# A decoder layer with 32 experts: pairs of weight transfers from the fourth expert on in place of the sixth

## The chip, the cores and the metric

One core of one Trainium2 chip runs the kernel. The metric is the time of the whole kernel in microseconds (us). Before the change three runs took 1206.84, 1207.43 and 1208.53 us, median 1207.43.

## The reference

One layer over 256 tokens of 1024 features, all in float32. A normed input is projected to eight groups of 1024 columns; a gated short convolution and a causal attention with 16 heads are computed from them, each has an output projection, both are gated, summed and projected once more, and added to the input. Then comes the part that takes three quarters of the time, the routed experts:

```python
logits = (hn @ router_w + router_b)              # 256 tokens x 32 experts
top_val, top_idx = lax.top_k(logits, 4); top_w = softmax(top_val)
gu = xb @ w_gate_up[e] + b_gate_up[e]            # 1024 -> 2048, for the tokens of expert e
gate = jnp.minimum(gu[:, :D_FF], 7.0); up = jnp.clip(gu[:, D_FF:], -7.0, 7.0)
act = (up + 1.0) * (gate * jax.nn.sigmoid(1.702 * gate))
y = act @ w_down[e] + b_down[e]                  # 1024 -> 1024, weighted and added per token
```

A last norm gives the output. Each expert has 8 MB of w_gate_up and 4 MB of w_down, and each byte of them is read once.

## The kernel before, in words

The projections of the mixers come first (up to about 290 us). Then the experts follow one after another, all 32 with up to 64 tokens each. Per expert TensorE multiplies the gathered tokens by w_gate_up (L969), gathers the tokens of the next expert (L911) and flips them (L930 is the bias ahead of it all, L940 the flip), adds the output of the expert before into the sum (L945, L947), flips the activations (L1010) and multiplies by w_down (L1022). VectorE and ScalarE work on the results in between.

**Units and buffers.** The weights come in units of 2 MB, 16 KB per partition: units 0 to 3 of an expert are w_gate_up, 4 and 5 are w_down (`EXPERT_UNITS` is 6). Over all experts, unit i belongs to expert i // 6, counted from 0. There are eleven buffers for units. The first eleven units fill them in order; from then on ten of them are used in turn (`TURN`), and the eleventh, which holds unit 10 alone, is kept for the gain of the last norm. So unit 11 takes the place of unit 0, units 12 to 20 those of 1 to 9, and unit i from 21 on that of unit i - 10. `unit_ahead` returns this earlier unit, `buffer_place` the place, and `BUFFER_ORDER` puts the places into memory so that an even unit and the odd one behind it lie side by side.

**Who issues.** SP's queue issues every weight transfer, in the order of the units. Ahead of each it waits on `unit_used`, which TensorE raises when it is done with a unit. One transfer has a queue on all 16 DMA engines, and the transfers of SP are taken one behind the other. An ordinary transfer (L556, `load_expert_unit`) brings one unit. For an expert in `PAIRED_EXPERTS`, experts 5 to 29, a transfer (L566, `load_pair`) brings two neighbouring units, 4 MB, 32 KB per partition; it is issued when the place of the second of them is free, so it waits for `unit_ahead(i + 1)`. TensorE then waits once for the two (`wait_expert_unit` returns at once for the odd unit). `signals` counts how often the semaphore of a place has been raised: the odd unit of a pair raises none.

The 25 experts 5 to 29 are also those that TensorE's program runs as a loop of five turns with five experts each (`expert_passes`, `PERIOD` is 5, `LOOP_FROM` 5 and `LOOP_TO` 30); the experts before and behind are written out. All other engines have every expert written out.

Of the kernel before, what the change touches and what calls it, by code (L numbers as in the profile page):

```python
# [118 lines left out]
PERIOD = math.lcm(EXPERT_UNITS, TURN) // EXPERT_UNITS  # L119
LOOP_FROM = PERIOD  # L120
LOOP_TO = LOOP_FROM + (EXPERTS - 1 - LOOP_FROM) // PERIOD * PERIOD
PAIRED_EXPERTS = range(LOOP_FROM, LOOP_TO)


def buffer_place(i):
# [9 lines left out]
def leads_pair(i):  # L135

    return i % 2 == 0 and i // EXPERT_UNITS in PAIRED_EXPERTS

# [1487 lines left out]
```

## Time and profile before

| | |
|---|---|
| median of three runs | 1207.43 us |
| the profiled execution | 1206.99 us, its span 1205.2 us |
| TensorE busy | 1172.8 us, 97% of the span |
| DMA engines busy, queue of the weights | 91.3% of 16 engines' span |
| mean over the span | 377 GB/s, 453.88 MB |
| pairs | 75 transfers of 4 MB |
| single units | 40 of 2 MB, and four halves of 1 MB for the last expert |

The span goes from the first to the last instruction of the profiled execution. A transfer's time to landing goes from its issue to the last of its 16 semaphore increments, so it holds the time in which it stands behind earlier transfers.

### The profile page before, as it was taken

Reading aid. Unit: us, or ns where it says so; the run is one execution under the profiler, and the core shown is the slowest. Engines: PE = TensorE matmul, PEld = TensorE weight load, DVE = VectorE, ACT = ScalarE, POOL = GpSimd, SP = SyncE. Lnnn points to the kernel's source line nnn. Section 1 sums busy time; section 2 is a strip of 40 time slices with the busy share of each in tenths; the row PEclk is TensorE's granted clock in tenths of the full one; section 3 lists DMA queues with packets and bytes.
Section 4 is the critical chain, followed back from the end, with each engine's and each line's share of the span. In section 5 each row is a group of like instructions: output and inputs, shape, how many; then the busy total and the mean of one; then the engine's idle time right before and its main releaser. Section 6 shows DMA issues by size and latency. Waiting matters only on the chain.

```text
span 1205.2 us, 14678 instructions
## 1 busy us (share of the span) xinstructions
PE 1172.8 (97%) x6292; PEld 593.7 (49%) x6292; DVE 355.4 (29%) x706; ACT 286.1 (24%) x454; POOL 154.8 (13%) x60
## 2 busy tenths in 40 slices
PE   9999999999999999999999999999999999999996
PEld 9988888786333333333333333334333333333332
DVE  5647932353222222222222222222222222222212
ACT  6855544533111111111111111111111111111112
POOL 4552266763000000000000000000000000000000
PEclk9999999999999999999999999999999999999999
DMA  9965345679999999999999999999999999999996
GB/s 328 298 197 157 114 147 194 235 269 410 426 429 426 404 431 433 434 428 431 431 431 434 431 433 433 427 434 430 432 433 433 432 433 429 430 435 431 428 424 251
DMA packets 55004, 453.88 MB, mean 377 GB/s; under 512 B 5424, under 2 KB 26032, under 8 KB 39728
## 3 DMA queue, kind: packets, MB, share of 16 engines
q1 hardware_dynamic: 54816, 453.02, 91.3%
q8 instruction: 29, 0.48, 0.2%
q10 hardware_dynamic: 144, 0.26, 0.1%
q14 instruction: 15, 0.12, 0.0%
HBM read 452.22 MB, written 1.05 MB: 376 GB/s over the span
## 4 chain that ended last, share of the span: by engine, by line
PE 75%; DMA 16%; DVE 4%; ACT 2%; POOL 1%; issue 1%; DVEq 0%; ACTq 0%; POOLq 0%
PE ps L969 28%; DMA weights<-in_w_gate_up 16%; PE ps L1022 16%; PE ps L781 9%; PE ps L758 8%; PE ps L911 3%; PE ps L945 2%; PE ps L930 2%; PE ps L947 2%; PE ps L940 2%; PE ps L1010 1%; POOL w_lo L653 1%; PE ps L688 1%; ACT area_a L1249 1%; DVE w_lo L1295 1%
## 5 line engine op out<-in xcount | busy, mean ns | idle before, releaser
L969 PE MATMUL ps<-weights,area_a 128*64 128x512 f32 x2048 | 459.3, 596 | 9.1 <-DMA weights<-in_w_gate_up 9.1
L969 PEld LDWEIGHTS ps<-weights,area_a 128*64 128x64 f32 x2048 | 142.7, 137 | 282.8 <-issue 259.8
L1022 PE MATMUL ps<-weights,area_a 128*64 128x512 f32 x1024 | 226.8, 595 | 8.5 <-ACT area_a L1249 6.8
L653 POOL TENSOR_TENSOR w_lo<-ring,w_hi 128x1024 fp32r<-128x1024 f32 x44 | 139.7, 3176 | 128.8 <-ACT w_hi L1090 117.5
L1540 DVE TENSOR_SCALAR area_a<-ps 128x512 f32<-128x512 f32 x32 | 22.1, 692 | 438.0 <-PE ps L969 438.0
L1022 PEld LDWEIGHTS ps<-weights,area_a 128*64 128x64 f32 x1024 | 73.6, 137 | 141.1 <-issue 130.7
L1561 DVE SCALAR_TENSOR_TENSOR y_lo<-ps,small,y_hi 128x512 fp32r<-128x512 f32 x64 | 48.1, 751 | 212.6 <-ACT y_hi L1254 182.6
L1090 ACT CAST w_hi<-ring 128x2048 fp32r<-128x2048 f32 x43 | 82.1, 1909 | 97.7 <-PE ps L781 61.8
L758 PE MATMUL ps<-a_hi,w_hi 128*128 128x256 f32 x320 | 91.8, 287 | 0.8 <-POOL w_lo L653 0.8
L758 PE MATMUL ps<-a_lo,w_hi 128*128 128x256 f32 x320 | 90.5, 283 | 0.0
L758 PE MATMUL ps<-a_hi,w_lo 128*128 128x256 f32 x320 | 90.5, 283 | 0.0
L1295 DVE TENSOR_TENSOR w_lo<-ring,w_hi 128x1024 fp32r<-128x1024 f32 x43 | 59.7, 1388 | 85.0 <-ACT w_hi L1090 84.9
L1238 ACT COPY area_a<-ps 128x512 f32<-128x512 f32 x31 | 18.2, 586 | 279.9 <-PE ps L911 279.9
L1240 ACT ACTIVATE area_a<-area_a 128x512 f32<-128x512 f32 x32 | 20.2, 630 | 211.8 <-DVE area_a L1540 211.8
L758 PEld LDWEIGHTS ps<-a_hi,w_hi 128*128 128x128 f32 x320 | 61.3, 192 | 2.7 <-issue 1.7
L1254 ACT ACTIVATE y_hi<-ps,small 128x512 fp32r<-128x512 f32 x32 | 22.0, 687 | 170.0 <-PE ps L1022 170.0
L758 PEld LDWEIGHTS ps<-a_lo,w_hi 128*128 128x128 f32 x320 | 61.4, 192 | 0.0
L758 PEld LDWEIGHTS ps<-a_hi,w_lo 128*128 128x128 f32 x320 | 61.3, 192 | 0.0
L911 PE MATMUL ps<-n_tok,tab 128*64 128x512 f32 x256 | 60.6, 592 | 0.0
L945 PE MATMUL ps<-y_hi,scat_sb 128*128 128x512 f32 x128 | 53.9, 421 | 0.9 <-ACT y_hi L1256 0.9
L947 PE MATMUL ps<-y_lo,scat_sb 128*128 128x512 f32 x128 | 50.6, 395 | 0.0
L781 PE MATMUL ps<-w_hi,a_hi 128*128 128x512 f32 x128 | 50.0, 391 | 0.2 <-DVE w_lo L1295 0.2
(158 smaller groups left out, 996.7 us busy)
## 6 DMA issues: line engine op xcount, KB each, us to landing
weights<-in_w_gate_up SPq DMA_DIRECT2D x50, 4096.0 KB, 32.4
weights<-in_w_down SPq DMA_DIRECT2D x25, 4096.0 KB, 33.8
weights<-in_w_gate_up SPq DMA_DIRECT2D x27, 2048.0 KB, 12.2
ring<-in_w_in SPq DMA_DIRECT2D x31, 1024.0 KB, 6.5
weights<-in_w_down SPq DMA_DIRECT2D x13, 2048.0 KB, 11.7
ring<-in_w_conv_out SPq DMA_DIRECT2D x4, 1024.0 KB, 5.0
ring<-in_w_attn_out SPq DMA_DIRECT2D x4, 1024.0 KB, 5.0
ring<-in_w_out SPq DMA_DIRECT2D x4, 1024.0 KB, 5.0
```

Source lines behind the costliest of these rows:

```text
L653: pool.tensor_tensor(w_lo[n % AHEAD][:, UNIT // 2:], ring[n % RING][:, UNIT // 2:], w_hi[n % AHEAD][:, UNIT // 2:].bitcast(F32), ALU.subtr ...
L758: mm = pe.matmul(ps[:, bank, m * COLS:(m + 1) * COLS], w_parts[wp][:, k, m * P:(m + 1) * P], x_parts[xp][:, k, :], start=(k + m + wp + xp ...
L781: mm = pe.matmul(ps[:, bank, :], x_parts[xp][:, KH * half + k, t * P:(t + 1) * P], w_parts[wp][:, k, :], start=(half + k + xp + wp == 0), ...
L911: mm = pe.matmul(ps[n * SLOTS:(n + 1) * SLOTS, XG, :], onehot[:, t, :], n_tok[:, t, n * HALF:(n + 1) * HALF], start=(t == 0), stop=(t == T ...
L930: pe.matmul(ps[h * SLOTS:(h + 1) * SLOTS, GATE + b, q * COLS:(q + 1) * COLS], pick[rows, q, :], b_gu[rows, :].rearrange("p (a h c) -> p h ...
L945: pe.matmul(ps[:, 4 + 2 * t + n, :], scat_sb[:, t, :], y_hi[:, n, :], start=False, stop=False, skip_group_check=True)
L947: return pe.matmul(ps[:, 4 + 2 * t + n, :], scat_sb[:, t, :], y_lo[:, n, :], start=False, stop=True, skip_group_check=True)
L969: mm = pe.matmul(ps[h * SLOTS:(h + 1) * SLOTS, GATE + b, :], xg_t[:, 2 * (u % 2) + r2, (u // 2) * SLOTS:(u // 2 + 1) * SLOTS], cols[:, h], ...
L1022: return pe.matmul(ps[h * SLOTS:(h + 1) * SLOTS, Y0 + n, :], act_t[:, r2, v * SLOTS:(v + 1) * SLOTS], buffer_of(it, GU_UNITS + v, turn)[:, ...
L1090: act.copy(w_hi[n % AHEAD][:], ring[n % RING][:]).then_inc(hi_done, 1)
L1295: dve.tensor_tensor(w_lo[n % AHEAD][:, 0:UNIT // 2], ring[n % RING][:, 0:UNIT // 2], w_hi[n % AHEAD][:, 0:UNIT // 2].bitcast(F32), ALU.sub ...
L1561: dve.scalar_tensor_tensor(out=y_lo[:, n, :], in0=ps[:, Y0 + n, :], scalar=w_slot[:, 0:1], in1=y_hi[:, n, :].bitcast(F32), op0=ALU.mult, o ...
```

## The change

Pairs begin with expert 3 in place of expert 5. The units 18 to 29 come in six transfers of 4 MB in place of twelve of 2 MB. TensorE's loop still begins at expert 5.

```diff
@@ -119,7 +119,8 @@
 PERIOD = math.lcm(EXPERT_UNITS, TURN) // EXPERT_UNITS
 LOOP_FROM = PERIOD
 LOOP_TO = LOOP_FROM + (EXPERTS - 1 - LOOP_FROM) // PERIOD * PERIOD
-PAIRED_EXPERTS = range(LOOP_FROM, LOOP_TO)
+PAIRED_FROM = 3
+PAIRED_EXPERTS = range(PAIRED_FROM, LOOP_TO)
```

The condition that SP waits for, for pairs and for single units, is not edited:

```python
if leads_pair(i):
    sp.wait_ge(unit_used, N_MIX + unit_ahead(i + 1) + 1)
    load_pair(it, e, u)
    continue
if u % 2 and leads_pair(i - 1):
    continue
sp.wait_ge(unit_used, N_MIX + unit_ahead(i) + 1)
```

## Rows read from the trace of the kernel before

**Rows 1.** The page: engines' busy time, the instructions' queue, two kinds of weight transfers.
```profile
PE 1172.8 (97%) x6292; PEld 593.7 (49%) x6292; DVE 355.4 (29%) x706; ACT 286.1 (24%) x454; POOL 154.8 (13%) x60
...
q8 instruction: 29, 0.48, 0.2%
...
weights<-in_w_gate_up SPq DMA_DIRECT2D x50, 4096.0 KB, 32.4
...
weights<-in_w_gate_up SPq DMA_DIRECT2D x27, 2048.0 KB, 12.2
```
**Rows 2.** Chain of waits in order of time: start us, length us, engine, line.
```profile
353.06 7.02 PE ps L969 x32
...
380.81 7.02 PE ps L969 x32
...
844.04 7.11 PE ps L1022 x32
851.17 37.84 DMA weights<-in_w_gate_up
...
1082.10 40.03 DMA weights<-in_w_gate_up
1122.18 3.65 PE ps L969 x16
```
**Rows 3.** TensorE's waits from 820 to 1150 us: total, times, longest.
```profile
PE ps L969 <- DMA weights<-in_w_gate_up: 9.1, 16, 0.9
```
**Rows 4.** Timeline of SP's issues: start of the first, us to the last's end.
```profile
332.36 20.02 SPq L556 DMA_DIRECT2D weights<-in_w_gate_up  x4
356.68 3.76 SPq L556 DMA_DIRECT2D weights<-in_w_down  x2
365.26 14.87 SPq L556 DMA_DIRECT2D weights<-in_w_gate_up  x4
384.44 3.76 SPq L556 DMA_DIRECT2D weights<-in_w_down  x2
```
**Rows 5.** Stretches of the run: engines' busy time, clock, share of DMA, GB/s.
```profile
303.00:341.70 38.70, 37.55 (x191) 13.46 (x187) 6.97 (x16) 6.32 (x10) 0.00 (x0) 1.00 1.01 428
397.30:415.00 17.70, 17.41 (x94) 7.45 (x96) 5.14 (x13) 2.60 (x5) 0.00 (x0) 1.00 0.99 393
550.00:1030.00 480.00, 470.47 (x2358) 179.79 (x2356) 103.68 (x238) 65.01 (x119) 0.00 (x0) 1.00 1.00 432
252.50:256.30 3.80, 3.80 (x23) 3.24 (x22) 0.80 (x1) 0.73 (x1) 3.05 (x1) 1.00 0.00 0
```
**Rows 6.** Single transfers by line: when issued, and below it their time to landing.
```profile
L556 SPq DMA_DIRECT2D weights<-in_w_gate_up x1: 328/328/328, 255.6 to 255.6; - x1
...
DMA to landing us min/median/max: 7.2/7.2/7.2
...
L556 SPq DMA_DIRECT2D weights<-in_w_down x1: 328/328/328, 328.9 to 328.9; - x1
...
DMA to landing us min/median/max: 12.8/12.8/12.8
...
L556 SPq DMA_DIRECT2D weights<-in_w_gate_up x1: 328/328/328, 337.5 to 337.5; - x1
...
L556 SPq DMA_DIRECT2D weights<-in_w_down x1: 328/328/328, 387.9 to 387.9; - x1
...
DMA to landing us min/median/max: 13.1/13.1/13.1
...
L566 SPq DMA_DIRECT2D weights<-in_w_gate_up x1: 328/328/328, 397.3 to 397.3; - x1
...
DMA to landing us min/median/max: 13.8/13.8/13.8
...
L566 SPq DMA_DIRECT2D weights<-in_w_gate_up x1: 328/328/328, 407.6 to 407.6; - x1
...
DMA to landing us min/median/max: 14.9/14.9/14.9
...
L566 SPq DMA_DIRECT2D weights<-in_w_down x1: 328/328/328, 415.6 to 415.6; - x1
...
DMA to landing us min/median/max: 16.6/16.6/16.6
```

## The prediction

> **What bounds the kernel now.** I read the page's engine shares first: TensorE is busy for 97% of the span, so at first sight nothing that a transfer does can matter [rows 1]. The chain of waits corrects this. From expert 3 at 380.81 us up to 844.04 us it holds TensorE work only, but from 851.17 us on its long links are weight transfers, each some 40 us from issue to landing; the last is issued at 1082.10 and lands at 1122.1, and the third unit of expert 29 starts at 1122.18 [rows 2]. The waits of TensorE in that stretch say the same with small numbers: 16 waits of 9.1 us in all, only for landings [rows 3]. So the kernel has two halves. In the first the DMA works ahead of TensorE, which takes its own time per expert (from 353.06 to 380.81 us, 27.7 us, the same links of two neighbouring experts [rows 2]). One expert's weights are six units of 2,097,152 bytes, 12.58 MB, and at 432 GB/s [rows 5] that is 29.1 us. The DMA is thus 1.4 us slower per expert, its lead is eaten up, and from 851 us on TensorE waits for it. The end is the DMA's: any time that the 16 DMA engines lose between the first expert and the last comes out at the end once, however much slack TensorE had at that moment. The question is only what the stream of weights loses or gains around the changed experts.
>
> I number the 2 MB units from expert 0: unit i belongs to expert i/6, so experts 3 and 4 are units 18 to 29. "Lead" is the time from a transfer's issue to the landing of the one queued before it: what the engines still have to do.
>
> **The change part by part.**
>
> Issue times. A single unit i waits until unit i-10 is used. A pair waits for the second of its two: pair 18/19 for unit 8, pair 20/21 for unit 11 (place 0 was filled by unit 11, since buffer 10 drops out of the turn), pair 22/23 for 13, then 15, 17, 19. These moments are in the trace, as SP issued a single at each of them: four from 332.36 (units 18 to 21, the last at 332.36 + 20.02 - 0.33 = 352.05), two from 356.68 (the second at 360.1), four from 365.26 (the last at 379.8), two from 384.44 (the second at 387.9) [rows 4]. Unit 19 was issued at 337.5, on unit 8 [rows 6]. TensorE does not wait for weights there, so the moments stay where they are. Twelve transfers become six; SP's queue holds nothing else there, and TensorE loses six waits that cost nothing (semaphores already up).
>
> Rate (a gain). 2.097 MB at the 428 GB/s of the singles is 4.90 us; 4.194 MB at the 432 of the pairs is 9.71, or 4.855 per unit [rows 5]. In fact the twelve singles took more: unit 17 lands at 328.9 + 12.8 = 341.7, unit 29 at 387.9 + 13.1 = 401.0 [rows 6], 59.3 us; six pairs are 58.3. Gain: 1.0 us, of which 0.5 is stray delay that I charge again below.
>
> The start of the pairs (a gain, as it moves). In the kernel before, pair 30/31 is issued at 397.3 with a lead of 3.7 and lands at 411.1: 0.4 over 9.7. Pair 32/33 is issued at 407.6 with a lead of 3.5 and lands at 422.5: 1.7 over. Pair 34/35 is issued at 415.6 with 6.9 and lands at 432.2: nothing over [rows 6]. The DMA ran at 393 GB/s in 397.3 to 415 [rows 5]; 17.7 us x 39/432 is 1.6 us. So the switch costs 2.1 us now, and a lead under 4 us is too short. These two will find leads of 5 us and more (below): gain 2.1.
>
> Pair 18/19 (a loss). Issued at 337.5, on unit 17's landing of 341.7: a lead of 4.2. The rows nearest are 3.7 (0.4 lost) and 6.9 (none), and 3.5 (1.7 lost) is the far bound; I take 0.3, bounds 0 and 1.7. It lands at 351.7.
>
> Pair 20/21 (the loss that decides). Before, unit 20 was issued on its own in between, on unit 9. Now nothing is issued between 337.5 and 352.05, and the queue is empty at 351.7: the engines go idle, and have to be started again. How long a pair takes on an empty queue no row shows. From below: a single on an empty queue (nothing moved in 252.5 to 256.3, issue inside it [rows 5]) lands after 7.2 us [rows 6], 2.3 more than its 4.9; a pair would then take 12.0, landing at 364.1. From above: pair 32/33 landed 14.9 after its issue, 5.2 over its own 9.7 [rows 6]; the same here is 367.0. I take 12.9, nearer to the empty-queue row since nothing stands in the way, plus something for the doubled row: 364.9. Against 351.7 + 9.7 that is 3.5 us lost.
>
> The Trainium skill ("DMA: Bandwidth & Descriptors", section "Anatomy of one DMA") gives a fixed cost of about 2.0 us plus bytes/436 GB/s per transfer, fitted on GpSimd's path; for this pair that makes 11.6 us, and the sum would be 1.3 us lower. The trace has 7.2 for a single where the fit gives 6.8.
>
> The later pairs. 22/23 is issued at 360.1 with a lead of 4.8, 26/27 at 379.8 with 384.3 - 379.8 = 4.5, 28/29 with 6, pair 30/31 at 397.3 on 403.7 with 6.4, 32/33 with 5.8. The shortest, 4.5, lies between rows that lost 0.4 and nothing; I take nothing, bounds 0 and 0.4. Seven pairs from 20/21's landing to that of 34/35 are 68.0 us: 432.9.
>
> Stray delay. The queue for instructions moves 29 packets with 0.2% of 16 x 1205 us, 1.3 us each [rows 1], and a packet is on one of the 16 engines and holds up that one. A transfer lands with its slowest engine. Before, some engines were late already, and another's delay hid behind theirs. After the idle stretch all start level, and the first fetch shows in full: 1.2 us, bounds 0.3 and 1.7. Pair 34/35 lands at 434.1.
>
> The sum. 434.1 - 432.2 = +1.9 us. By terms: 0.3 + 3.5 + 1.2 added, 1.0 + 2.1 removed. From there both streams are the same transfers back to back, with a lead that only grows. Is there cover? Units 18 to 21 are needed from 380.81 on, and land before 365: TensorE does not stop. But this hides nothing, as the wait for the DMA after 851 is what ends last; it comes 1.9 us more late. Profiled, 1205.2 of span and 1.8 around it are 1207.0; with 1.9, 1208.9. The median of the runs stands 0.4 above the profiled one: **1209.3 us**.
>
> **The rivals.**
>
> A. The restart is as dear as the dear pair: 20/21 lands at 367.0, or 26/27 loses too. For it: every pair so far with a lead under 4 us lost more than a single would. Against: pair 32/33 met running transfers, this one idle engines. 2.1 more, up to 3: +4.0, 1211.4.
>
> B. Faster: the hole is cheap. The start on an empty queue takes 12.0 and levels the engines, so that the late ones give back their delay instead of gathering one. Then 364.1 + 68.0 is 432.1 less up to 1.3 for the slowest engine, -0.1 to -1.4: 1206.4 at its middle. It decides from the point at which 20/21's landing plus stray delay lies below 364.2. For it: levelling is certain if all go idle. Against: the fetches go on afterwards, and 364.1 is the floor.
>
> C. No change: TensorE's 97% is the bound after all and the shift dies in its slack, 1207.4. For it: the long stretch of the chain without a transfer. Against: 16 waits after 820 us [rows 3], the last 1122.1, with nothing behind it that has slack for 1.9 us.
>
> D. Each transfer pays its start-up in the queue too. By the rows 7.2 - 4.9 = 2.3 us, six times: -13.8, 1193.6. The Trainium skill's fixed 2.0 us in the section above would give -12 by this reading. Against: singles behind one another move 428 GB/s [rows 5], 4.90 us each; there is no room for 2.3.
>
> E. The change does not take: experts 3 and 4 still come as singles, 1207.4.
>
> **How the numbers follow.** Forecast 0.58, A 0.22, B 0.09, C 0.07, D 0.02, E 0.02. The forecast's own range is +0.6 to +3.3. The bounds of the unknown costs are +0.2 (364.1 and 0.3) and +4.9 (367.0, 1.7 and 0.4). The range for 8 in 10 leaves out D, most of B and the end of A: 1206.9 to 1211.4. What a measurement of this kernel can tell from no change is about 0.2%, 2.4 us; the forecast lies 0.5 inside it. Slower by more: three tenths of the forecast and nearly all of A, 0.38. Faster by more: D and a rest of B, 0.05. Within: 0.57.
>
> **What would show it.** SP's issues: pairs at 337.5, 352.05, 360.1, one before 379.8, then 379.8 and 387.9; on the page 54 and 27 pairs in place of 50 [rows 1] and 25. The step on 20/21: its time to landing 12.0 to 15, mine 12.9, and 0 GB/s for some 2 us around 352 to 354. The start of the pairs: no dip in 397.3 to 415, and landing times of some 16 us for the pairs issued at 397.3 and 407.6. The sum: 34/35 lands at 434.1. If it lands later but the end does not move, C is right; if the end moves by something other than this shift, the bound after 851 is not what I say.

## The result, and the profile after

The changed kernel takes 1210.42 us, median of 13 runs (1209.82 to 1212.12), against 1207.31 us for the kernel before in 13 runs (1206.12 to 1208.53). The ratio is 1.0028 with a 95% interval of 1.0020 to 1.0035: **3.1 us slower by the medians**, where +1.9 was forecast. That is inside the stated range, and beyond the 0.2% (2.4 us) that was to divide "slower" from "within": the side that had been given 0.38, not the 0.57.

The changed kernel was profiled twice. In the first of the two executions everything ahead of the experts ended 1.4 us later (span 1210.2 us); the second (span 1208.6 us) issues unit 17 at 329.0 us, as the kernel before does, so its moments can be laid beside [rows 2 to 6] without a shift. Its page:

```profile
span 1208.6 us, 14672 instructions
...
q8 instruction: 29, 0.48, 0.2%
...
weights<-in_w_gate_up SPq DMA_DIRECT2D x54, 4096.0 KB, 34.2
weights<-in_w_down SPq DMA_DIRECT2D x27, 4096.0 KB, 35.5
weights<-in_w_gate_up SPq DMA_DIRECT2D x19, 2048.0 KB, 12.7
```

Its chain of waits in order of time, start and length in us:

```profile
852.16 40.05 DMA weights<-in_w_gate_up
...
1085.53 40.03 DMA weights<-in_w_gate_up
1125.61 3.65 PE ps L970 x16
```

The change did take: 54 and 27 pairs. The chain has the same form as [rows 2], only later: the landing that expert 29 waits for comes at 1125.56 in place of 1122.13, and what follows it is the same work. So 3.4 us of these two executions' difference stand in the stream of weights, all of it ahead of this point. TensorE's waits for landings between 780 and 1150 us, against the 9.1 us and 16 waits of [rows 3], show the same in small:

```profile
PE ps L970 <- DMA weights<-in_w_gate_up: 11.9, 21, 0.9
```

Where does the stream lose them? The same execution, SP's issues in time (against [rows 4]):

```profile
337.58 14.87 SPq L567 DMA_DIRECT2D weights<-in_w_gate_up  x2
360.18 0.33 SPq L567 DMA_DIRECT2D weights<-in_w_down  x1
```

Six of its transfers by line, each with its time to landing (against [rows 6]):

```profile
L567 SPq DMA_DIRECT2D weights<-in_w_gate_up x1: 328/328/328, 337.6 to 337.6; - x1
...
DMA to landing us min/median/max: 14.0/14.0/14.0
...
L567 SPq DMA_DIRECT2D weights<-in_w_gate_up x1: 328/328/328, 352.1 to 352.1; - x1
...
DMA to landing us min/median/max: 12.4/12.4/12.4
...
L567 SPq DMA_DIRECT2D weights<-in_w_down x1: 328/328/328, 360.2 to 360.2; - x1
...
DMA to landing us min/median/max: 15.7/15.7/15.7
...
L567 SPq DMA_DIRECT2D weights<-in_w_gate_up x1: 328/328/328, 397.4 to 397.4; - x1
...
DMA to landing us min/median/max: 17.3/17.3/17.3
...
L567 SPq DMA_DIRECT2D weights<-in_w_gate_up x1: 327/327/327, 407.6 to 407.6; - x1
...
DMA to landing us min/median/max: 16.8/16.8/16.8
...
L567 SPq DMA_DIRECT2D weights<-in_w_down x1: 328/328/328, 415.7 to 415.7; - x1
...
DMA to landing us min/median/max: 18.4/18.4/18.4
```

Two stretches, with the rate in GB/s in the last column (against [rows 5]):

```profile
351.00:354.50 3.50, 3.50 (x30) 1.32 (x28) 2.33 (x6) 0.84 (x2) 0.00 (x0) 1.00 0.53 150
...
397.30:415.00 17.70, 17.41 (x94) 7.50 (x94) 5.20 (x13) 2.61 (x5) 0.00 (x0) 1.00 1.02 441
```

Between 337.6 and 352.1 SP issues nothing. The pair before lands at 351.6, so the queue is empty at 352.1: in 351 to 354.5 the engines move 150 GB/s. The pair then needs 12.4 us. The next, issued at 360.2, lands at 375.9, 11.4 behind it, where a pair takes 9.7. The old gap at the start of the pairs is gone, 441 GB/s in place of 393. Pair 34/35 lands at 415.7 + 18.4 = 434.1, in place of 432.2: here the stream is 1.9 us late. The rest of the 3.4, some 1.5, comes behind this point, where both kernels issue the same transfers.

**A second quantity.** A transfer has landed when its 16 increments are there, one from each DMA engine. The Trainium skill ("DMA: Bandwidth & Descriptors", section "Why a DMA increments its semaphore by 16 and not by 1") says that the engines finish independently and that the semaphore counts them; here the first and the last increment of one transfer lie 1.8 us apart at unit 19 and 4.0 at unit 179 in the changed kernel's second execution (2.7 and 3.3 in the two of the kernel before), so the trace agrees. The table separates the two: the mean of the 16 increments, and the last one, which TensorE waits for. Times are counted from the issue of unit 17, so that a late start of the experts drops out; "lag" is last less mean.

```
                 unit 35                unit 99   unit 179 (last pair)
kernel           mean    last    lag    lag       mean    last    lag    median, us
before           101.7   103.3   1.6    1.3       801.8   802.9   1.1    1207.3
before, again    101.2   102.4   1.2    0.7       801.4   803.2   1.7    1207.7
changed          103.5   104.7   1.2    2.0       803.7   806.4   2.7    1210.4
changed, again   103.5   105.1   1.6    2.6       803.7   806.3   2.6    1210.4
late_singles     103.8   105.0   1.2    2.1       804.0   806.5   2.5    1210.7
late20           103.7   105.0   1.3    2.1       804.0   806.7   2.7    1210.8
from2            103.6   105.2   1.6    2.6       803.9   806.4   2.6    1210.3
split20          103.1   104.9   1.8    1.7       803.3   804.8   1.5    1209.7
from4            102.3   104.3   2.0    1.4       802.4   804.1   1.7    1208.6
late30           110.1   111.4   1.3    1.0       810.3   812.4   2.1    1216.3
from5u           101.0   102.4   1.4    2.0       801.7   804.5   2.9    1209.9
from6u           100.0   101.0   1.0    1.8       800.7   803.1   2.4    1208.4
from10u          100.0   101.0   1.0    2.7       801.5   804.0   2.5    1209.5
from6loop        100.1   101.3   1.2    1.7       800.3   802.8   2.5    1206.5
```

The kernel before and the changed one: in the mean 2.0 us apart at unit 35 (103.5 against 101.2 and 101.7, averaged), and 2.1 at unit 179. In the lag they are level at unit 35, and 1.2 apart at unit 179. Together 3.3, against 3.1 by the medians.

### The profile page after: what moved, and what is told of

Same layout as the page of the kernel before. It is cut to its first block, busy times and chain, and to the rows that moved or that the text cites. A ratio compares the mean times of both kernels' runs of the same rounds, so it can differ in the third digit from the quotient of the medians.

```text
span 1210.2 us, 14672 instructions
## 1 busy us (share of the span) xinstructions
PE 1172.9 (97%) x6292; PEld 592.9 (49%) x6292; DVE 357.0 (30%) x706; ACT 286.3 (24%) x454; POOL 154.0 (13%) x60
## 4 chain that ended last, share of the span: by engine, by line
PE 71%; DMA 21%; DVE 4%; ACT 2%; POOL 1%; issue 1%; SPq 1%; DVEq 0%; ACTq 0%
PE ps L970 26%; DMA weights<-in_w_gate_up 20%; PE ps L1023 15%; PE ps L782 9%; PE ps L759 7%; PE ps L912 3%; PE ps L946 2%; PE ps L948 2%; PE ps L931 2%; PE ps L941 1%; PE ps L1011 1%; DMA ring<-in_w_in 1%; DVE w_lo L1296 1%; ACT area_a L1250 1%; POOL w_lo L654 1%
```

## The experiments

Theory 1: the loss is the hole at 342 to 352, where pair 20/21 waits for unit 11. Its rivals: something that each pair costs, by size or number. Theory 2, from the changed kernel's first profile: the part behind pair 34/35 is the slowest engine's lag.

**The changed kernel again.**

> The changed kernel once more, to see how much of its loss comes back in another execution. Theory 1 (idle DMA engines): pair 20/21 is again issued on an empty queue, lands about 12.4 us after its issue, and pair 34/35 stands 1 to 2 us later than in the kernel before, counted from the issue of the single unit 17. Theory 2 (slowest engine): the part of the loss behind pair 34/35, which was 2.0 us in the first profile, comes from instruction fetches that happen to fall on the engine that is slowest already; it is then as large again only if the fetches fall on the same engines in each execution. Time 1210.4 by both.

1210.40 us, ratio 1.0026 (1.0016 to 1.0036). Its rows are those shown above. The lag at unit 179 is 2.7 in the first execution and 2.6 in this one. The part of the loss behind pair 34/35, 2.0 us in the first, is 1.5 in this one.

**Only the moment, not the size.** Kernel before, units of 2 MB:

```diff
-sp.wait_ge(unit_used, N_MIX + unit_ahead(i) + 1)
+late = i % 2 == 0 and e in (3, 4)
+sp.wait_ge(unit_used, N_MIX + unit_ahead(i + 1 if late else i) + 1)
```

> The kernel before, with units of 2 MB throughout experts 3 and 4, but the even unit waits for what a pair would wait for; only the moment of issue is that of the changed kernel. Theory 1: units 18 and 19 are issued at 337.5, nothing until 352.05, the queue runs empty, 20 lands 7.2 us after and 21 4.9 later at 364.2; pair 34/35 at 432.5 to 433.5: +0.3 to +1.3 in the stream, and what the slowest engine adds as in the changed kernel, so +1 to +3, 1208.3 to 1210.3. Rival (the 32 KB rows cost, not the wait): no change, 1207.3.

1210.74 us, ratio 1.0030 (1.0019 to 1.0041). The whole loss is there without one 4 MB transfer more; it is 0.4 above the range that was expected (up to 1210.3). The rival "rows of 32 KB" is out as its cause.

**Only unit 20's wait.**

```diff
-sp.wait_ge(unit_used, N_MIX + unit_ahead(i) + 1)
+sp.wait_ge(unit_used, N_MIX + unit_ahead(i + 1 if i == 20 else i) + 1)
```

> The kernel before, with one wait changed: the single unit 20 waits for unit 11 in place of unit 9. Unit 18, 19 and 22 to 29 as before, pairs from expert 5. Theory 1: this one wait is the change's whole loss. Units 18 and 19 land at 346.6 and 351.5, the queue is empty until 352.05, 20 and 21 land at 359.3 and 364.2, and the rest follows: 1210.4 to 1210.7, as the kernel whose even units in experts 3 and 4 all wait. Rival (the waits of the other pairs share the loss): less than +2, under 1209.3.

1210.78 us, ratio 1.0030 (1.0018 to 1.0043). One wait, one unit of 2 MB issued 10 us later, costs all of it. Its timeline of SP's issues:

```profile
332.19 20.49 SPq L556 DMA_DIRECT2D weights<-in_w_gate_up  x4
356.51 3.76 SPq L556 DMA_DIRECT2D weights<-in_w_down  x2
```

And the rate, last column, in the stretch in which the kernel before streams without a gap:

```profile
352.00:354.50 2.50, 2.50 (x24) 0.96 (x19) 1.71 (x5) 0.58 (x1) 0.00 (x0) 1.00 0.72 203
```

**More pairs.** `PAIRED_FROM = 2`:

> Pairs begin with expert 2 (unit 12): three pairs more than the changed kernel. Theory 1: pairs 12/13 and 14/15 are issued with leads of 2.3 and 1.3 and lose about 3 us between them, but pair 20/21 waits for unit 11 at 352.05 in either kernel and lands 12.4 after; what was lost ahead of it is swallowed by that wait. So the same time as the changed kernel within 0.5 us, 1210.4. Rival (cost by the number of pairs, or by each short lead): 1.5 times the loss or more, 1212.

1210.33 us, ratio 1.0025 (1.0016 to 1.0034). Three pairs more and two more short leads change nothing. Whatever the stream lost before 352, the wait for unit 11 sets the same moment for pair 20/21, and the rival's 1212 is out. But the details differ from what was expected:

```profile
L567 SPq DMA_DIRECT2D weights<-in_w_gate_up x1: 328/328/328, 353.1 to 353.1; - x1
...
DMA to landing us min/median/max: 14.1/14.1/14.1
```

The experts start 0.9 us late in this execution. The last increment of pair 18/19 comes at 354.7, so the queue is not quite empty at 353.1, and pair 20/21 needs 14.1 us, not 12.4. That is one engine: the mean of its 16 increments comes 35.2 us after the issue of unit 17, in the changed kernel's two executions 35.1 and 35.0.

**Pairs from expert 4**, `PAIRED_FROM = 4`:

> Pairs begin with expert 4 (unit 24). Theory 1: units 20 and 21 are issued on their own, so there is no hole at 342 to 352. Pair 24/25 is issued at 369.5 with a lead of 1.6 on unit 23's landing at 371.1 and lands at 381.9, pair 26/27 has a lead of 2.1 and lands at 392.2, the next have 4 and more: 34/35 lands at 431 to 432, against 432.2 before. So -0.9 to +0.3 against the kernel before, 1206.4 to 1207.6, far from the changed kernel. Rival (each pair early in the run costs of itself, by its size or the coarser landing): half of the change's cost, +1.5, 1208.9.

1208.62 us, ratio 1.0010 (1.0001 to 1.0019). The hole's loss goes by more than half, but +1.5 is above the +0.3 that I allowed, and the time does not part theory 1 from the rival, which had said 1208.9.

**Units 20 and 21 apart:**

```diff
-return i % 2 == 0 and i // EXPERT_UNITS in PAIRED_EXPERTS
+return i % 2 == 0 and i != 20 and i // EXPERT_UNITS in PAIRED_EXPERTS
```

> The changed kernel with units 20 and 21 alone as singles, each on its own wait; five pairs stay. Theory 1: no empty queue at 352; pair 22/23 is issued at 360.1 with a lead of 1.4 and lands at 372.5, the next two have leads of 3 and lose some 0.5 each, 34/35 lands at 431.7: -0.5 to +0.5 against the kernel before, 1206.8 to 1207.8, that is about 3 us less than the changed kernel. Rival (cost by the number of pairs): five sixths of the loss stay, 1209.9.

1209.71 us, ratio 1.0019 (1.0010 to 1.0028). A miss for my numbers: 0.7 less than the changed kernel, not 3, and the rival that counts pairs had said 1209.9. By this time alone it would be right; what puts it out are late20 and late_singles, which have the loss without a pair more, and from2, which has three pairs more and no more loss. The hole is gone, but its place is taken. Its pairs behind the two single units, by line, with their time to landing:

```profile
L567 SPq DMA_DIRECT2D weights<-in_w_down x1: 327/327/327, 360.0 to 360.0; - x1
...
DMA to landing us min/median/max: 13.5/13.5/13.5
...
L567 SPq DMA_DIRECT2D weights<-in_w_gate_up x1: 328/328/328, 369.4 to 369.4; - x1
...
DMA to landing us min/median/max: 14.7/14.7/14.7
...
L567 SPq DMA_DIRECT2D weights<-in_w_gate_up x1: 327/327/327, 379.7 to 379.7; - x1
...
DMA to landing us min/median/max: 15.0/15.0/15.0
```

Unit 21 lands at 361.0, so the pair at 360.0 has a lead of 1.0; it needs 13.5, not the 12.4 of an empty queue, and the two behind it lose another 0.9 each, with leads of 4.1 and 4.4. I had 12.4, and 0.5 each. In from4 the leads are 1.6 and 2.5 and the landings 12.7 and 14.6, where I had 12.4 for both. So theory 1 stands by late20, late_singles and from2, and its price list for short leads was too low. It does not follow that a queue with a little work left restarts more dearly than an empty one. From its issue to the mean of its 16 increments a pair took:

```
                              lead    mean    last increment
changed, both, pair 20/21     none    11.9    12.4
late30, pair 30/31            none    12.0    13.3
split20, pair 22/23           1.0     12.0    13.5
from2, pair 14/15             1.2     11.9    12.1
from4, pair 24/25             1.6     12.0    12.7
from2, pair 20/21             1.6     12.1    14.1
from2, pair 12/13             2.5     11.9    12.3
from4, pair 26/27             2.5     12.4    14.6
```

The mean is the same with no work left as with a lead of 1 to 1.6 us, and at 2.5 it is so once and 0.5 longer once: so short a lead is worth as little as none. What the last increments differ by is mostly the lag of single engines.

**Pairs later than before.** With `LOOP_FROM` moved, TensorE's loop holds 20 experts, and its program is longer; the control keeps the pairs at expert 5:

```diff
-LOOP_FROM = PERIOD
-LOOP_TO = LOOP_FROM + (EXPERTS - 1 - LOOP_FROM) // PERIOD * PERIOD
-PAIRED_EXPERTS = range(LOOP_FROM, LOOP_TO)
+LOOP_FROM = 5          # control; 6 and 10 in the other two
+LOOP_TO = LOOP_FROM + 20
+PAIRED_EXPERTS = range(LOOP_FROM, 30)
```

> Control for the next two: pairs begin with expert 5 as in the kernel before, but TensorE's loop has four turns in place of five and its last five experts are written out, so its program is longer. All theories: 1207.3, unless the additional instruction fetches cost something; then up to +1.

> Pairs begin with expert 6 (unit 36), one expert later than before; loop over experts 6 to 25. Theory 1: the lead of singles grows by 1.65 us per expert, so pair 36/37 is issued at 425.0 with a lead of 5.4 and nothing is lost at the switch: the 2.1 us go, three pairs' better rate (0.25) goes too: -1.9 against the control, 1205.4. Rival (what a pair costs is not its lead): +0.3, as only the rate is lost. Rival 2 (the slowest engine decides, and the idle stretch levels the engines): the gain is given back in part, between -1 and 0.

> Pairs begin with expert 10; loop over experts 10 to 29. Theory 1: no loss at the switch, as with expert 6, but the rate of 15 pairs is lost at 0.08 each, 1.2 us: -0.9 against the control, 1206.4, and 1.0 more than with expert 6. Rival: the rate counts and nothing else, +1.2.

1209.92, 1208.39 and 1209.52 us, ratios 1.0021 (1.0012 to 1.0030), 1.0008 (0.9999 to 1.0017) and 1.0017 (1.0008 to 1.0026). The control missed: +2.6 where at most +1 was allowed. Against it, expert 6 gives -1.5 (theory 1: -1.9; rival 2, the levelling: -1 to 0) and expert 10 gives -0.4 (-0.9); the rivals had +0.3 and +1.2. The means at unit 35 are 1.0 earlier without a gap at the switch, and from expert 10 the better rate of twelve more pairs is missing in the mean at unit 179: 0.8 us, where 12 x 0.08 = 1.0 was expected. What the longer program costs: the control has 35 packets for instructions in place of the 29 of [rows 1], from its DMA view,

```profile
q8 instruction: 35, 0.57, 0.2%
```

and a lag of 2.9 at unit 179. The last landing there is 1.5 late; the other 1.1 us arise behind it, where the stream was not followed further. The six additional packets lie between 1014 and 1146 us; the one at 1069 takes the lag from 1.8 to 3.1. What makes the other 1.1 us is open.

**The kernel before again.**

> The kernel before, profiled a second time. The step left open is the stretch behind pair 34/35: in the first profiles the kernel before needs 699.7 us from there to the landing of the last pair (178/179), the changed one 701.2 to 701.7. Averaged over the 16 engines both need 700.2; the difference is how far the slowest engine lies behind the average, which in the kernel before shrinks from 1.6 to 1.1 us and in the changed one grows from 1.2 to 2.7. Theory 2a (it belongs to the kernel: which engine the instruction fetches fall on, and what the idle stretch at 398 to 411 levels): 1.1 again within 0.3. Theory 2b (chance of one execution): a lag of 1 to 3, and a time of the same spread.

1207.69 us in its runs, ratio to the kernel it copies 1.0003 (0.9994 to 1.0012). Its lag is 0.7 at unit 99 and 1.7 at unit 179, not 1.1 within 0.3. So part of the lag is chance of an execution; but at unit 99 the two executions of the kernel before (1.3, 0.7) and the two of the changed kernel (2.0, 2.6) do not overlap.

**A second hole in the changed kernel.**

```diff
-sp.wait_ge(unit_used, N_MIX + unit_ahead(i + 1) + 1)
+sp.wait_ge(unit_used, N_MIX + unit_ahead(i + (3 if i == 30 else 1)) + 1)
```

> The changed kernel, with pair 30/31 held back until unit 23 is used (407.6 in place of 397.3), which makes a second hole at 405 to 410. Its cost by the empty queue: 407.6 + 12.4 = 420.0 against 414.2, +5.8. Theory 2a (such a hole levels the engines, and the kernel before had one there): the slowest engine's lag on the average at pair 178/179 falls from 2.6 back to 1.1, so 1210.4 + 5.8 - 1.5 = 1214.7. Rival (no levelling): 1216.2.

1216.29 us, ratio 1.0073 (1.0059 to 1.0087). By the time alone the rival, 1216.2. But this pair took 13.3 us to its last increment on its empty queue, not 12.4, and the mean of the stream went 6.6 us later (110.1 against 103.5), not 5.8. The lag at unit 99 fell to 1.0, from 2.0 and 2.6. The increments show the levelling itself: at pair 28/29, ahead of this hole, three engines stand 0.9 to 1.4 us behind the eighth of the 16; at pair 30/31, behind it, 15 increments lie within 0.5 us, and only one stands out, by 1.3, at a packet for instructions at 415 us. So the hole does level the engines; at unit 179 most of it is lost again (2.1 against 2.6), and theory 2a's 1.5 was too much.

**A version for expert 6 without the longer program.** Expert 5's units come singly, its even units on semaphores of their own, and the loop's first expert waits for those too:

```diff
+if turn is not None and turn[1] == 0:
+    eng.wait_ge(single_in[u // 2], 16)
 eng.wait_ge(buffer_in[at], loads * 16)
...
+if e == LOOP_FROM:
+    sp.wait_ge(unit_used, N_MIX + unit_ahead(i) + 1)
+    load_expert_unit(it, e, u, buffer_in[place(it, u - 1)[0]] if u % 2 else single_in[u // 2])
+    continue
 if leads_pair(i):
```

> A version meant to beat both: pairs from expert 6, with TensorE's loop and program as in the kernel before (expert 5's even units raise semaphores of their own, for which the loop's first expert waits). The control with the longer program lay 2.6 us over the kernel before, and pairs from expert 6 lay 1.5 under that control. Theory 1: no hole at the switch, the mean of the stream 1.7 us earlier at unit 43, so 1205.6. Theory 2a: without the hole at 398 to 411 nothing levels the engines; the slowest stands 2.5 behind the average and takes back 1.4 of it, 1207.0.

1206.46 us, 3.9 less than the changed kernel's 1210.40, and ratio 0.9994 (0.9985 to 1.0003) to the kernel before: not distinguishable from it. It was meant to beat both, and beats only the changed one. Its first two pairs, by line, with their time to landing:

```profile
L569 SPq DMA_DIRECT2D weights<-in_w_gate_up x1: 328/328/328, 424.9 to 424.9; - x1
...
DMA to landing us min/median/max: 14.9/14.9/14.9
...
L569 SPq DMA_DIRECT2D weights<-in_w_gate_up x1: 328/328/328, 435.2 to 435.2; - x1
...
DMA to landing us min/median/max: 14.3/14.3/14.3
```

Its rate, last column, in the stretch of the old gap:

```profile
397.30:415.00 17.70, 17.41 (x94) 7.45 (x95) 5.00 (x13) 2.46 (x5) 0.00 (x0) 1.00 1.00 427
```

With leads of 5.1 and 4.6 nothing is lost at the switch, and the mean of the stream is 1.3 us earlier at unit 179 (800.3 against 801.6). The lag of 2.5 takes 1.1 of it back. The time lies between theory 1 (1205.6) and theory 2a (1207.0), nearer to 2a.

## Why the prediction was right, and where it was not

**What bounds the kernel: right.** The whole delay of the stream came out at the end. late30 shows it best: its hole at 405 lies more than 400 us ahead of the first moment at which TensorE waits for weights, and of 6.6 us in the mean 5.9 are in the time. Rival C is out, and so is rival D, which had the change 13.8 us faster.

**Issue times: right** to 0.1 us, 337.6, 352.1, 360.2 and 387.9. Rival E is out.

**Pair 18/19: right.** 14.0 to landing where 14.2 was predicted; nothing lost.

**Pair 20/21: right in kind, 0.5 too dear.** 12.4 in both executions, where the bounds were 12.0 and 14.9 and I took 12.9; it lands at 364.5 in place of 364.9. Rival A's landing at 367.0 is out, though its time, 1211.4, is as near to the measured one (1.0 off) as mine (1.1 off): the time alone does not part the two.

The 12.4 stand over the 11.6 that I estimated by the Trainium skill's fit for GpSimd's path ("DMA: Bandwidth & Descriptors", section "Anatomy of one DMA"): here the measurement decides.

**The start of the pairs: right**, the leads of 7.6 and 7.1 at 397 and 407 lost nothing, and no dip is left. Rival B counted on this gain and a cheap hole; its floor of 364.1 was nearly met (364.5), but the engines did not stay level: the stray delay behind it was 434.1 - 364.5 - 68.0 = 1.6, where I took 1.2 (in the first execution it was 1.2). (By its own bounds, -0.1 to -1.4, rival B's middle is 1206.7, not 1206.4.) The packets cost more than the 1.3 us each that I worked out from a share rounded to 0.2%: each sets one engine back by about 1.5.

With this the sum up to pair 34/35 is +1.9, as forecast, by two terms that were off in opposite directions. That it meets the 1.9 so well is luck: counted from the issue of unit 17, the four pairings of the two executions of each kernel give 1.5 to 2.7, in the middle 2.1.

**"From there both streams are the same transfers back to back": this step failed.** In the mean of the engines it holds: from unit 35 to 179 the kernel before takes 700.2 us and the changed one 700.2. But the last increment needs 1.3 us more. It gets them in steps. One shows in the times to landing of two neighbouring pairs, issued at 546 and 554 us. By line, in the kernel before:

```profile
L566 SPq DMA_DIRECT2D weights<-in_w_gate_up x1: 327/327/327, 546.2 to 546.2; - x1
...
DMA to landing us min/median/max: 22.3/22.3/22.3
...
L566 SPq DMA_DIRECT2D weights<-in_w_down x1: 328/328/328, 554.3 to 554.3; - x1
...
DMA to landing us min/median/max: 23.9/23.9/23.9
```

The same two in its second execution:

```profile
DMA to landing us min/median/max: 21.2/21.2/21.2
...
DMA to landing us min/median/max: 22.9/22.9/22.9
```

The same two in the changed kernel, second execution:

```profile
L567 SPq DMA_DIRECT2D weights<-in_w_gate_up x1: 328/328/328, 546.3 to 546.3; - x1
...
DMA to landing us min/median/max: 23.8/23.8/23.8
...
L567 SPq DMA_DIRECT2D weights<-in_w_down x1: 328/328/328, 554.3 to 554.3; - x1
...
DMA to landing us min/median/max: 27.0/27.0/27.0
```

A pair takes 9.7 and the next is issued 8.1 later, so 1.6 more is the ordinary step. The kernel before has it (1.6 and 1.7); the changed one steps by 3.2. At 572 us lies one of the packets for instructions. The same step beyond the ordinary one, 1.1 to 1.6 us, is at that packet in late_singles and late20, and in the first profile of the changed kernel (1.1); it is in neither profile of the kernel before, nor in late30, split20 and from4. Those that have it had their last idle stretch at 352; those that don't had another behind it, in which engines at least ran short of work, between 360 and 411. (from2, idle last at 353, has its step one packet earlier, at 545.)

The records don't say on which engine a packet runs, but the 16 increments of neighbouring pairs, sorted and laid side by side, do tell how late the engine was that it hit: across such a packet 15 of them keep their distances within 0.05 us, and one falls back by 1.4 to 1.7. Where that one stood against the mean of the 16, in us (minus is ahead of it):

```
                        ahead of the packet    behind it    lag of the last
changed                        +0.6              +2.0         1.1 -> 2.0
changed, again                 +1.2              +2.6         1.2 -> 2.6
late_singles                   +0.7              +2.1         1.0 -> 2.1
late20                         +0.7              +2.3         0.9 -> 2.3
from2 (packet at 545)          +1.2              +2.7         1.2 -> 2.7
before                         -1.1              +0.3         1.4 -> 1.4
before, again                  -1.1              +0.3         0.9 -> 0.8
late30                         -0.5              +0.9         1.1 -> 1.0
from4                          -0.9              +0.5         1.6 -> 1.5
split20                        -0.2              +1.2         1.8 -> 1.7
```

In these ten executions the packet cost time only where it hit an engine that was late already. In the changed kernel's second execution this engine can be followed back from pair to pair: it is the one that the packet at 365 us had set back, the first behind the hole (in from2 it is the one that is last already at pair 20/21). In the first execution and in late_singles it stands among others that are within 0.05 us, and can't be told from them. In the kernel before there was a packet at 365 as well, but between it and 572 lies the idle stretch at 397 to 411, over which the distances are not kept. So my reading is that an idle stretch wipes out what single engines are behind, and that the one at 397 to 411, which the change removes, was paid for but also gave something back. The levelling is shown in late30; that the stretch at 397 to 411 did it in the kernel before is argued from this table, not shown by a run of its own. The versions with pairs from expert 6 and 10 had no idle stretch at either place and reach a lag of 1.7 to 2.7 at unit 99 as well. But the stretch is no sure protection: from5u has it, and at the packet of 441 us its last but one engine was hit, so that its lag at unit 99 is 2.0.

How the lag changes from unit 99 to unit 179 varies from one execution to the next, in the kernel before from -0.2 to +1.0, in the changed one from 0.0 to +0.7, mostly in one step at about 1020 us.

So the prediction had the mechanism, the place and the sum up to it, and missed a term of 1.2 us behind it: it charged the engines' stray delay once and then treated 16 engines as one.

## What to carry to other kernels

Where a stream of transfers sets the end, the early part in which it runs ahead of the compute engine is no free ground: an issue condition that lets its queue run empty once costs that time at the end. Before transfers are joined, look up for each pair what the later of its two buffers waits for, and how much work the queue still has at that moment; the place where a buffer leaves the rotation is the one to look at first. Judge such a stream by the last engine's increments and by their mean.

## What the runs showed of the hardware that I had not expected

- A pair of 4 MB with a lead (from issue to the previous landing) of 4.6 or more lost at most 0.2 us in the mean of the 16 increments. With a lead of up to 1.6 us or none at all it took 11.9 to 12.1 to the mean, and 12.1 to 14.1 to the last increment; between 2.5 and 4.4 it lost 0 to 2.4 us by the last increment and up to 1.3 in the mean. A single unit of 2 MB with a lead of 4.3 lost nothing (issued at 352.0 in the kernel before, landed 9.3 later).
- The 16 engines drift apart: the first and last increments of one transfer are 1.8 us apart at unit 19 and 4.0 to 4.4 at unit 179 (changed kernel, from6loop; 2.7 and 3.3 in the kernel before), while their mean advances by 9.71 us per pair, and by 9.8 at a packet for instructions.
- TensorE's program is fetched in packets of 16 KB about 25 us apart up to 572 us, while the loop's first turn runs, and then for nearly 600 us not at all. Each sets one of the 16 engines back by about 1.5 us. Writing five experts out again makes them 35 in place of 29 and cost 2.6 us, with the same transfers.
- What such a packet costs the stream depends on the engine that it hits: nothing where that engine was ahead of the others, up to 1.6 us where it was the latest.
